# Latent attention: order of VectorE's norms, refills and low parts, and two ScalarE operations given to VectorE

**Trace summary.** The page is one execution under the profiler, slowest core; times in us unless marked ns, Lnnn a source line. Parts: engine busy times, 40 slices in busy tenths (PEclk is TensorE's granted clock), DMA queues, the critical chain, the costliest instruction groups (busy, mean ns, idle before and its releaser), DMA issues.

```text
span 1233.8 us, 26439 instructions
## 1 busy us (share of the span) xinstructions
PE 1221.5 (99%) x10067; PEld 1178.2 (95%) x10067; DVE 883.9 (72%) x1735; ACT 708.7 (57%) x1411; POOL 162.1 (13%) x166
## 2 busy tenths in 40 slices
PE   9999999999999999999999999999999999999998
PEld 8998999999997799999999899999999999999998
DVE  6988777776777877777677977666565877766543
ACT  6878555544465846555448865654345775555432
POOL 1111400002301040000472013000120002200000
PEclk9999999999999999999999999999999999999999
DMA  8332444435541235544466334555553333555551
GB/s 336 124 123 106 149 177 182 184 120 179 209 153 69 70 137 191 185 172 150 169 226 257 120 137 179 198 180 197 181 195 139 138 132 143 191 185 186 190 184 56
DMA packets 31711, 203.45 MB, mean 165 GB/s; under 512 B 3632, under 2 KB 4656, under 8 KB 11264
## 3 DMA queue, kind: packets, MB, share of 16 engines
q1 hardware_dynamic: 30672, 198.67, 44.5%
q0 software_dynamic: 800, 3.21, 0.7%
q10 hardware_dynamic: 144, 0.28, 0.1%
HBM read 201.09 MB, written 1.05 MB: 164 GB/s over the span
## 4 chain that ended last, share of the span: by engine, by line
PE 91%; DVE 5%; ACT 3%; issue 1%; POOL 0%; ACTq 0%; DVEq 0%; POOLq 0%
PE ps L740 27%; PE ps L742 26%; PE ps L741 26%; DVE w_lo L1870 1%; ACT B_S L1600 1%; PE ps L1159 1%; PE ps L1125 1%; PE ps L1144 1%; PE ps L835 1%; PE ps L836 1%; PE ps L837 1%; DVE B_S L2216 0%; DVE E_S L2324 0%; PE ps L1237 0%; PE ps L961 0%
## 5 line engine op out<-in xcount | busy, mean ns | idle before, releaser
L1870 DVE TENSOR_TENSOR w_lo<-raw,w_hi 128x1024 fp32r<-128x1024 f32 (+2 forms) x392 | 462.0, 1211 | 88.4 <-ACT w_hi L1360 87.6
L1360 ACT ACTIVATE w_hi<-raw 128x1024 fp32r<-128x1024 f32 (+2 forms) x392 | 377.2, 1002 | 184.3 <-PE ps L742 184.2
L740 PE MATMUL ps<-x_hi,w_hi 128*128 128x256 f32 (+2 forms) x1384 | 397.8, 287 | 2.1 <-issue 2.0
L741 PE MATMUL ps<-x_lo,w_hi 128*128 128x256 f32 (+2 forms) x1384 | 392.9, 284 | 0.0
L742 PE MATMUL ps<-x_hi,w_lo 128*128 128x256 f32 (+2 forms) x1384 | 392.4, 284 | 0.0
L740 PEld LDWEIGHTS ps<-x_hi,w_hi 128*128 128x128 f32 x1384 | 261.2, 189 | 5.1 <-issue 3.6
L741 PEld LDWEIGHTS ps<-x_lo,w_hi 128*128 128x128 f32 x1384 | 261.0, 189 | 0.5
L742 PEld LDWEIGHTS ps<-x_hi,w_lo 128*128 128x128 f32 x1384 | 261.0, 189 | 0.0
L740 PE MATMUL ps<-X_x_hi,w_hi 128*128 128x256 f32 (+2 forms) x568 | 162.5, 286 | 0.0
L742 PE MATMUL ps<-X_x_hi,w_lo 128*128 128x256 f32 (+2 forms) x568 | 161.3, 284 | 0.0
L741 PE MATMUL ps<-X_x_lo,w_hi 128*128 128x256 f32 (+2 forms) x568 | 160.8, 283 | 0.0
(11 more groups left out here) (351 smaller groups left out, 1851.5 us busy)
## 6 DMA issues: line engine op xcount, KB each, us to landing
raw<-in_weights SPq DMA_DIRECT2D x159, 1024.0 KB, 4.8
raw<-in_weights SPq DMA_DIRECT2D x32, 704.0 KB, 4.0
raw<-in_weights SPq DMA_DIRECT2D x4, 832.0 KB, 4.3
E_bias<-in_even_bias POOLq DMA_DIRECT2D x4, 768.0 KB, 8.3
raw<-in_weights SPq DMA_DIRECT2D x4, 512.0 KB, 7.9
out<-h SPq DMA_DIRECT2D x8, 128.0 KB, 4.6
cst<-in_consts SPq DMA_DIRECT2D x1, 808.0 KB, 12.4
h<-in_tokens SPq DMA_DIRECT2D x1, 544.0 KB, 6.6
```

Of the source, the lines that this page charges most:

```text
L740: pe.matmul(target, hi, xs[0], start=start, stop=False)
L741: pe.matmul(target, hi, xs[1], start=False, stop=False)
L1360: act.activation(w_hi[:, to + a:to + b], raw[:, fr + a:fr + b], ACT.Copy).then_inc(hi_made, 1)
L1870: dve.tensor_tensor(w_lo[:, to + a:to + b], raw[:, fr + a:fr + b], w_hi[:, to + a:to + b].bitcast(F32), ALU.subtract).then_inc(lo_made, 1)
```

**Timings so far.**

| what | us |
|---|---|
| median of three runs (lowest, highest) | 1236.16 (1234.9, 1238.27) |
| the profiled execution's own time | 1235.6 |
| its span in the profile | 1233.8 |
| PE busy in the span | 1221.5 (99%) |
| DVE busy | 883.9 (72%) |
| ACT busy | 708.7 (57%) |

**Reference program.**

```python
xn = rms_norm(h, g_norm)
ckv = xn @ w_dkv                                   # 256 latents and 32 rotary columns
c_kv = rms_norm(ckv[..., :256], g_kv)
k_rope = rotary(ckv[..., None, 256:], ...)
kv = (c_kv @ w_ukv).reshape(B, L, 16, 64 + 64)     # k_nope and v of 16 heads
q = (rms_norm(xn @ w_dq, g_q) @ w_uq).reshape(B, L, 16, 64 + 32)
s = (q_nope . k_nope + q_rope . k_rope) * scale
p = softmax(where(mask, s, -inf))
h = h + (p @ v) @ w_o
```

**Modification.** Five edits, all in the latent stage. The norm of the last pair moves from step 34 to step 33. Values block 3 is evicted from PSUM by VectorE instead of ScalarE. The second copy of the meta columns' high part in PT3 is made by VectorE, behind its low part, instead of ScalarE. The low-part refill after block 21 is made before the norm of step 22 instead of behind it. The low-part refill after block 29 is made at step 31 instead of step 30, behind the maxima of step 31.

```diff
-NORM_AT = {..., "B": (14, 17, 22, 25, 28, 30, 32, 34)}
+NORM_AT = {..., "B": (14, 17, 22, 25, 28, 30, 32, 33)}
...
-            st.d_blocks = [s for s, q in enumerate(LATENT) if q[1] in ("c", "kr", "k") or q[1:3] == ("v", 5)]
+            st.d_blocks = [s for s, q in enumerate(LATENT) if q[1] in ("c", "kr", "k") or q[1:3] in (("v", 5), ("v", 3))]
...
             def latent_mix(a, n):
                 pe.wait_ge(pt_out, a.pt_out + n + 1)
                 pe.wait_ge(ptm2_out, n + 1)
-                pe.wait_ge(freedA, freed_a(a.st, latent("v", 3)))
+                pe.wait_ge(freedA, freed_a(a.st, latent("v", 2)))
+                pe.wait_ge(freedD, freed_d(a.st, latent("v", 3)))
...
             def latent_pt(a, n):
                 for e in range(2):
                     at = (n % 2 * 2 + e) * 384
-                    act.activation(oB["PT"][:, at:at + 384], bank(5 + e, 0, 384), ACT.Copy)
-                act.wait_ge(ptm_hi, n + 1)
-                act.activation(oB["PT3"][64:96, m:m + SEQ], oB["PT3"][0:32, m:m + SEQ].bitcast(F32), ACT.Copy).then_inc(pt_out, 1)
+                    op = act.activation(oB["PT"][:, at:at + 384], bank(5 + e, 0, 384), ACT.Copy)
+                op.then_inc(pt_out, 1)
...
             def latent_stage(st, a, x):          # VectorE
+                    if s == latent("v", 3):
+                        dve.wait_ge(done, st.turn + s + 1)
+                        dve.tensor_scalar(oB["V"][:, D + 512:2 * D], bank(bank_of(st, s)), oB["rk"][:, 1:2], None, ALU.mult)\
+                           .then_inc(freedD, 1)
...
                     if s == 7:
                         rope(st, 5)
+                    if s == 22:
+                        refill(st, 21)
                     for n in pair_at(NORM_AT, a, s):
                         latent_norm(a, n)
...
                         dve.tensor_tensor(oB["PT3"][32:64, at:at + SEQ], bank(2, 0, SEQ, slice(0, 32)),
-                                          oB["PT3"][0:32, at:at + SEQ].bitcast(F32), ALU.subtract).then_inc(ptm2_out, 1)
+                                          oB["PT3"][0:32, at:at + SEQ].bitcast(F32), ALU.subtract)
+                        dve.tensor_copy(oB["PT3"][64:96, at:at + SEQ], oB["PT3"][0:32, at:at + SEQ].bitcast(F32)).then_inc(ptm2_out, 1)
...
-                    if 2 <= s <= a.last + 1:
+                    if 2 <= s <= a.last + 1 and s not in (22, 30):
+                        if s == 31:
+                            refill(st, 29)
                         refill(st, s - 1)
```

More of the change, by code:

```diff
@@ L132 @@
 EXP_AT = {"A": (6, 8, 10, 14, 16, 18, 22, 24), "B": (13, 16, 22, 24, 27, 29, 31, 32)}
-NORM_AT = {"A": (7, 9, 11, 15, 17, 19, 23, 25), "B": (14, 17, 22, 25, 28, 30, 32, 34)}
+NORM_AT = {"A": (7, 9, 11, 15, 17, 19, 23, 25), "B": (14, 17, 22, 25, 28, 30, 32, 33)}
 PLACES = {"A": (3, 7, 11, 15, 19, 23, 27), "B": (3, 7, 11, 15, 19, 23, 27), "E": (7, 15, 21), "O": (7, 15, 21)}
```

**Outcome.** The kernel needs nearly the same time, 0.35% less.

The changed kernel takes 1231.58 us (median of six runs, 1231.15 to 1232.6); the kernel before, in its six runs by then, 1236.05 us (1234.9 to 1238.27). The ratio is 0.9964 of the medians, 0.9965 with a 95% interval of 0.9955 to 0.9975 by the runs: 4.5 us less, by the interval 3.1 to 5.6 us. The profiled execution took 1231.15 us, with a span of 1229.4 us.

What follows compares the result with a forecast made beforehand. TensorE, busy 99% of the span, was taken to set the time, so only its waits could be won: four waits of 3.0 us, almost wholly, plus perhaps 0.2 us restarts, 3.1 us less, 1236.2 to 1233.1 us; range 1231.0 to 1236.0.

Steps and rivals of the forecast that it cites:

- the class held likeliest, within 0.3%: Whole kernel: time within 0.3% of the kernel before, chance 0.61; faster by over 0.3% 0.34, slower by over 0.3% 0.05.
- the waits listed: TensorE, latent stage: two waits for a norm before a turn, 1.8 us, two for maxima, 1.2 us; ceiling 3.0 us.
- restarts of the matmul pipeline: TensorE, behind the four waits: perhaps 0.2 us more won from the matmul pipeline's restarts.
- Nothing given back: After the four waits: nothing won is given back later, since TensorE stays the limit.
- The first turn: Turn of pair 1, wait 1.0 us: copy and eviction leave ScalarE, so its exponentials start about 1.0 us earlier.
- The last norm: Last turn, wait 0.8 us: norm taken before the low part that idled 1.07 us, ending well before the turn.
- The two refills: VectorE: 1.02 us refill into idle time at step 22, 1.17 us refill behind pair 6's maxima; waits 0.5 and 0.7 us.
- VectorE's slack: VectorE gains an eviction of perhaps 0.65 us and eight copies of perhaps 0.3 us, mostly in idle stretches.
- The strongest way to the other side: A copy of up to 0.41 us delays VectorE at all eight pairs, TensorE waits: 3.3 us more, 1239.5 us.

**Why the prediction was right, and where it missed.**

The kernel became 4.5 us faster (1236.05 to 1231.58 us, 0.36%), and 3.58 us of it are shown to come from TensorE's waits in the latent stage, in the stretch from its first meta scores to its last mix: the waits for the norms of pairs 1 and 7 (1.02 and 0.79 us) and for the maxima of pairs 3 and 6 (0.52 and 0.66 us) are gone from the trace. That TensorE bounds the kernel and only its waits can be won, and that the edits would remove all four, was forecast and came so. The time lay 1.5 us under the forecast of 1233.1 us and within its range of 1231.0 to 1236.0 us; the class held likeliest, within 0.3%, was missed by a little, and the interval of the ratio (0.25% to 0.45%) reaches into it.

- The size of the sum. The forecast took the waits listed, 3.0 us, as the ceiling, and added 0.2 us for restarts of the matmul pipeline, of which 3.1 us were to come. No row shows a restart of that size. The stretch gave 3.58 us. This was the mis-sized term: a listed wait is counted from the modelled end of a matmul 0.28 us long, while the next one would have started 0.12 us after its start, so up to 0.16 us of each wait is not in the list; and 0.23 us were lost at the turn of pair 3 without any listed wait. Putting the refill of step 22 back behind its norm brought back 0.59 us at the scores and those 0.23 us with it.
- Nothing given back. That was forecast, and 0.19 us were given back: VectorE ends the eviction of values block 3 later against TensorE's work than ScalarE did, and TensorE's wait for its bank grew from 0.26 to 0.42 us.
- The other 0.9 us of the 4.5 are not shown to be the change's. In the profiles 0.5 us of it lie ahead of the stretch, where both kernels run the same code. Two profiles of eight, of the changed kernel and of the one with the last norm put back, had the shorter feed-forward step there (8.27 us against 8.37 us); whether that goes with the execution or with the build is open. The interval of the ratio (3.1 to 5.6 us) holds the 3.58 us.
- The first turn. The forecast counted the copy (0.41 us) and the eviction (0.69 us) by their times, for about 1.0 us at the turn of pair 1, and with both put back on ScalarE 1.02 us were lost there. The parts do not follow the times: the eviction put back alone lost 0.84 us there, because ScalarE also stands idle 0.27 us until TensorE has finished the block, with the exponentials of pair 1 behind it. The copy was worth the other 0.18 us, since the eviction behind it waits for its block anyway. With the eviction gone, the copy would hold the exponentials up by about 0.44 us, an estimate from the kernel before, where the copy starts at 381.61 us and the next operation at 382.05 us; that kernel was not run. The copy paid elsewhere: with both operations back 1.57 us were lost in the stretch, 0.5 us of them at two later pairs.
- The last norm. The forecast had its step from 34 to 33 take away the last wait, 0.8 us. That wait went, and TensorE came 0.95 us earlier there, but it did not hang on the step alone: with the norm put back at 34 and all else as changed, only 0.2 us returned. The low part in front of it had idled 1.07 us for ScalarE; with the copy moved from ScalarE to VectorE it idled 0.20 us. The step alone is enough too: with both operations back on ScalarE and the norm at 33, nothing was lost at the last turn. Either edit takes most of this wait away.
- The two refills. Moved into VectorE's idle time, as forecast: put back singly, the first cost 0.80 us in the stretch, the second a wait of 0.59 us as listed, 0.64 us by the starts. In that second run TensorE's clock fell as well, for 1.5 us more, which the forecast had no term for.
- VectorE's slack. The eviction took 0.75 us on VectorE (forecast 0.65) and the copy 0.28 us (0.3). The strongest way to the other side, VectorE late at all eight pairs for 3.3 us, did not come: with the copy made twice the kernel lost 0.35 us where eight delays would have made 2.2.

Put back, the two ScalarE operations together cost 1.57 us, the refills 0.80 and 0.64 us (without the fall of the clock) and the last norm 0.24 us: 3.25 us, against 3.58 us for all. The 0.3 us left over belong to no edit alone, as at the last turn, where either of two edits removes most of the wait.

**What to carry to other kernels.**

Where one engine is 99% busy, lay its instruction starts over each other in the two traces: a loss that the list of waits understates, or does not list, shows there as a step. An eviction costs the engine that makes it not only its time (0.69 us on ScalarE here) but also the idle time until its block is done (0.27 us here); look for an engine whose next work is not ready either. Try each edit by taking it out of the finished kernel: which wait an edit stands in front of does not tell what it is worth once the others are in.

**What the runs showed of the hardware.**

TensorE's clock can fall in the middle of a stretch that is otherwise busy. With the low-part refill after block 29 put back in front of the maxima of pair 6, TensorE waited 0.59 us until 422.21 us, then worked on without a listed wait, and from 426.47 to 428.41 us its 258-column matmuls started 0.215 us apart instead of 0.12 us. The granted clock was 1.00 up to 424.5 us, 0.50 from 425.3 to 428.5 us, which is the lower of its two levels (1.2 and 2.4 GHz), and 0.99 behind it. The fall cost 1.5 us, more than twice the wait. The Trainium skill (TensorE: Matmul & The Clock Gate, What's actually happening) says that a gate passes half or all of the pulses of the array's clock, by how busy the array has been; the granted clock of 0.50 and the two spacings agree with the half. The profile of the kernel before had four such waits, of 0.52 to 1.02 us, and a granted clock of 1.00 throughout the latent stage, so a wait of this size does not always bring the fall, and that the wait brought it here is not shown. The fall seems to come in the kernel before as well: of thirteen further runs, the two longest, 1237.55 and 1239.56 us, have the lowest granted clocks, 0.997 and 0.994, and the others (1235.1 to 1237.0 us) have 0.998 to 1.000. Whether the change makes it rarer was not tried.
